# Loads of two adjacent slabs, a split ring freed in three parts, and two turns moved back, in a hybrid decoder layer on eight cores

**Trace summary.** The page is one execution under the profiler, slowest core; times in us unless marked ns, Lnnn a source line. Parts: engine busy times, 40 slices in busy tenths (PEclk is TensorE's granted clock), DMA queues, the critical chain, the costliest instruction groups (busy, mean ns, idle before and its releaser), DMA issues.

```text
span 511.2 us, 6560 instructions; the slowest of 8 cores (505.3 to 511.2 us)
## 1 busy us (share of the span) xinstructions
PE 470.3 (92%) x2205; PEld 266.5 (52%) x2205; DVE 184.4 (36%) x213; ACT 182.9 (36%) x232; POOL 50.0 (10%) x65
## 2 busy tenths in 40 slices
PE   0999998999799999999999999999999999986664
PEld 0775665555366556556556556348888633321110
DVE  1897472754493732631441024461110110110101
ACT  2883548738557561250250122443321100020100
POOL 1470222303122120000000000000000000000000
PEclk9999999899899999999999999999999999999999
DMA  6999997688669789989789899999999999999994
GB/s 182 350 334 327 295 303 252 173 255 255 205 218 297 247 226 287 347 274 292 262 228 310 263 307 345 286 333 340 343 311 335 337 334 312 332 349 305 339 346 155
DMA packets 41952, 148.14 MB, mean 290 GB/s; under 512 B 4800, under 2 KB 5952, under 8 KB 41920
## 3 DMA queue, kind: packets, MB, share of 16 engines
q1 hardware_dynamic: 40912, 146.80, 89.5%
q10 hardware_dynamic: 1008, 0.92, 0.7%
HBM read 147.18 MB, written 0.52 MB: 289 GB/s over the span
## 4 chain that ended last, share of the span: by engine, by line
PE 76%; DMA 9%; SPq 6%; ACT 4%; issue 2%; DVE 2%; ACTq 0%; DVEq 0%
PE bank L611 27%; PE bank L601 12%; PE bank L602 10%; PE bank L603 10%; SPq L508 6%; DMA own_stage<-w_slabs 4%; DMA stage<-w_slabs 3%; PE bank L624 3%; PE bank L637 3%; PE bank L626 3%; PE bank L625 3%; DMA stage<-xT 2%; PE bank L652 1%; PE bank L719 1%; ACT L881 1%
## 5 line engine op out<-in xcount | busy, mean ns | idle before, releaser
L601 PE MATMUL bank<-act,w_hl 128*128 128x512 f32 x256 | 104.2, 407 | 13.7 <-DVE act L951 13.7
L602 PE MATMUL bank<-act,w_hl 128*128 128x512 f32 x256 | 100.6, 393 | 0.0
L603 PE MATMUL bank<-act,w_hl 128*128 128x512 f32 x256 | 100.4, 392 | 0.0
L611 PE MATMUL bank<-stage,x_own 128*64 128x512 f32 x376 | 91.3, 615 | 0.0
L601 PEld LDWEIGHTS bank<-act,w_hl 128*128 128x128 f32 x256 | 48.5, 189 | 46.4 <-issue 37.1
L943 DVE TENSOR_TENSOR w_hl<-stage,w_hl 128x1024 fp32r<-128x1024 f32 x35 | 44.7, 1287 | 41.8 <-ACT w_hl L775 41.5
L603 PEld LDWEIGHTS bank<-act,w_hl 128*128 128x128 f32 x256 | 48.5, 189 | 10.6
L602 PEld LDWEIGHTS bank<-act,w_hl 128*128 128x128 f32 x256 | 48.6, 190 | 9.3 <-issue 0.2
L611 PEld LDWEIGHTS bank<-stage,x_own 128*64 128x64 f32 x376 | 24.5, 139 | 46.9 <-issue 46.9
L775 ACT CAST w_hl<-stage 128x1024 fp32r<-128x1024 f32 x35 | 36.1, 1039 | 29.2 <-DMA stage<-w_slabs 21.0
L1018 DVE SCALAR_TENSOR_TENSOR xc<-xr_pad,cols,xc 128x512 f32<-128x512 f32 x32 | 25.7, 804 | 3.9 <-DVE xr_pad L1009 1.4
(11 more groups left out here) (220 smaller groups left out, 523.3 us busy)
## 6 DMA issues: line engine op xcount, KB each, us to landing
stage<-w_slabs SPq DMA_DIRECT2D x166, 512.0 KB, 8.9
late_stages<-w_slabs SPq DMA_DIRECT2D x29, 512.0 KB, 16.8
lru_stages<-w_slabs SPq DMA_DIRECT2D x20, 512.0 KB, 12.0
ring_stages<-w_slabs SPq DMA_DIRECT2D x12, 512.0 KB, 18.4
tok_stage<-w_slabs SPq DMA_DIRECT2D x9, 512.0 KB, 12.4
stage<-xT SPq DMA_DIRECT2D x8, 512.0 KB, 14.2
probs_stages<-w_slabs SPq DMA_DIRECT2D x8, 512.0 KB, 16.0
soft_stages<-w_slabs SPq DMA_DIRECT2D x6, 512.0 KB, 19.6
```

The costliest lines, as they stand in the source:

```text
L601: pe.matmul(dst, hi, act[:, k, 0, :], start=k == 0, stop=False)
L602: pe.matmul(dst, hi, act[:, k, 1, :], start=False, stop=False)
L603: mm = pe.matmul(dst, lo, act[:, k, 0, :], start=False, stop=k == KC - 1)
L611: mm = pe.matmul(dst[a * OWN:(a + 1) * OWN, :], own, slab[:, a * SEQ:(a + 1) * SEQ], start=k == 0, stop=last)
```

**Starting point.**

| | us |
|---|---|
| runs shown | 513.73, 514.15, 514.47 (median 514.15) |
| the profiled execution | 512.75 |
| its span, slowest core (7) | 511.2 |
| spans of the eight cores | 505.3 to 511.2 |
| mean granted TensorE clock, cores 0 to 7 | 0.990, 0.994, 0.996, 0.984, 0.995, 0.993, 0.988, 0.992 |
| PE busy (core 7) | 470.3 (92%) |
| VectorE, ScalarE, GpSimd busy | 184.4, 182.9, 50.0 |
| moved by DMA | 148.14 MB, mean 290 GB/s |

**Computes.**

```python
proj = einsum('bsd,de->bse', rms_norm(x, norm_g), w_in)
q, k, v, g_attn, xr, g_lru, m_attn, m_lru = split(proj)      # 5 parts of 1024, ... the last two of 2048
ya = moba_attention(norm(q), norm(k), v) * silu(g_attn)      # 8 heads of 128, causal, blocks of 256
yb = rg_lru(causal_conv(xr)) * silu(g_lru)                   # gated linear recurrence over the tokens
merged = sigmoid(m_attn) * (ya @ w_up_attn) + sigmoid(m_lru) * (yb @ w_up_lru)
x = x + merged @ w_out
pg = sigmoid(rms_norm(x, ple_norm_g) @ w_ple_gate + b_ple_gate)
x = x + (p @ w_ple) * pg
```

**Change tried.**

**Loads of two.** `LOADS` becomes a list of loads of one or two items, made by `make_loads`. From w = 149 on (eight before the first rows slab) loads come in pairs into two slots that lie beside each other in memory, as one DMA of 8 KB a partition: 58 pairs (54 of weights, 4 of rows slabs), 116 slabs, and the last three slabs one by one. Two rows slabs of a pair come ahead of the v slabs between them. For this the weights lie in a second tensor, `w_pairs`, and `x_rows` by pairs; tensors in SBUF are laid out anew, so that `tok` lies behind `stage`, `own` behind `lru` and `x1g` behind `merged`. SP waits for both slots' last slabs. A pair counts on the semaphore of its first slot.

**The ring by parts.** The six slots on the split ring open two at a time, when the rows slab that used that part last is used: `ring1` after slab 170, `ring2` after 173, `ring0` after 176.

**The turns.** gl_turn goes from behind slab 26 to behind slab 31, q_turn from behind 47 to behind 50. With q_turn the area `tok` opens later: its first load is slab 65, where it was slab 63.

```diff
-LOADS = ([("w", 0), ("x", 0), ("w", 1)] + [("x", i) for i in range(1, XT_SLABS // 2)] + [("w", 2), ("w", 3)]
-         + [("x", i) for i in range(XT_SLABS // 2, XT_SLABS)] + [("w", w) for w in range(4, NW)])
-LOAD_OF = {what: i for i, what in enumerate(LOADS)}
+PAIRS_FROM = ROWS_AT[0] - 8
+def make_loads():
+    first = ([("w", 0), ("x", 0), ("w", 1)] + [("x", i) for i in range(1, XT_SLABS // 2)] + [("w", 2), ("w", 3)]
+             + [("x", i) for i in range(XT_SLABS // 2, XT_SLABS)])
+    loads = [(item,) for item in first + [("w", w) for w in range(4, PAIRS_FROM)]]
+    loads += [(("w", w), ("w", w + 1)) for w in range(PAIRS_FROM, ROWS_AT[0], 2)]
+    for i in range(0, XT_SLABS, 2):
+        loads.append((("w", ROWS_AT[i]), ("w", ROWS_AT[i + 1])))
+        for k in range(0, 4, 2):
+            v = PAIR * (i - 1) + k
+            if v >= 0:
+                loads.append((("w", V_AT[v]), ("w", V_AT[v + 1])))
+    last = NW - 2 - (NW - V_AT[KC - 2]) % 2
+    loads += [(("w", w), ("w", w + 1)) for w in range(V_AT[KC - 2], last, 2)] + [(("w", w),) for w in range(last, NW)]
+    return loads
+LOADS = make_loads()
+LOAD_OF = {item: i for i, load in enumerate(LOADS) for item in load}
+assert sorted(LOAD_OF) == sorted([("w", w) for w in range(NW)] + [("x", i) for i in range(XT_SLABS)])
+SINGLES = [load for load in LOADS if load[0][0] == "w" and len(load) == 1]
+PAIRS = [load for load in LOADS if len(load) == 2 and SLABS[load[0][1]][0] != "rows"]
+ROWS_PAIRS = [load for load in LOADS if len(load) == 2 and SLABS[load[0][1]][0] == "rows"]
...
+RING_OF = {SPLIT_NO[ROWS_AT[i]] % SPLITS: ROWS_AT[i] for i in range(XT_SLABS - SPLITS, XT_SLABS)}
 AREAS = [("stage", STAGES, None, None), ("lru", 3, YB_AT, None), ("late", 8, LAST_HALF, None),
          ("merged", 1, LAST_UNIT, GROUP_END[GROUP_OF["ua", 0]]), ("x1g", 1, LAST_UNIT, GROUP_END[GROUP_OF["out", 0]]),
          ("own", 1, GROUP_END[GROUP_OF["ma", 1]], None), ("soft", 2, SOFT_AT + 2, None),
-         ("probs", 4, ROWS_AT[XT_SLABS - 1], None), ("ring", 6, ROWS_AT[XT_SLABS - 1], None),
-         ("px", 2, V_AT[KC - 1], None), ("tok", 1, later(GROUP_END[GROUP_OF["q", 0]], 10), None)]
+         ("probs", 4, ROWS_AT[XT_SLABS - 1], None), ("ring0", 2, RING_OF[0], None),
+         ("ring1", 2, RING_OF[1], None), ("ring2", 2, RING_OF[2], None),
+         ("px", 2, V_AT[KC - 1], None), ("tok", 1, later(GROUP_END[GROUP_OF["q", 0]], 16), None)]
...
-    for i, (what, n) in enumerate(LOADS):
+    for i, load in enumerate(LOADS):
+        what, n = load[0]
         while waiting and (waiting[0][2] is None or what == "w" and n > waiting[0][2] + len(last_in)):
             area, count, _, _ = waiting.pop(0)
             last_in.update({(area, j): None for j in range(count)})
-        retired = {area for area, _, _, until in AREAS if until is not None and what == "w" and n > until}
-        free = [s for s in last_in if s[0] not in retired]
-        taken = min(free, key=lambda s: -1 if last_in[s] is None else last_in[s])
-        slot_of.append(taken)
-        before.append(last_in[taken])
-        last_in[taken] = i
+        retired = {area for area, _, _, until in AREAS if until is not None and what == "w" and load[-1][1] > until}
+        age = {s: -1 if last_in[s] is None else LOAD_OF[last_in[s]] for s in last_in if s[0] not in retired}
+        if len(load) == 2:
+            at = min((s for s in age if BESIDE.get(s, (s[0], s[1] + 1)) in age),
+                     key=lambda s: max(age[s], age[BESIDE.get(s, (s[0], s[1] + 1))]))
+            taken = [at, BESIDE.get(at, (at[0], at[1] + 1))]
+        else:
+            taken = [min(age, key=lambda s: age[s])]
+        for item, s in zip(load, taken):
+            slot_of[item], before[item], last_in[s] = s, last_in[s], item
     return slot_of, before, last_in
-SLOT, BEFORE, LAST_LOAD = assign_slots()
-SLOTS = sorted(set(SLOT))
-LOADED = [16 * SLOT[:load + 1].count(SLOT[load]) for load in range(len(LOADS))]
+BESIDE = {("stage", STAGES - 1): ("tok", 0), ("lru", 2): ("own", 0), ("merged", 0): ("x1g", 0)}
+SLOT, BEFORE, LAST_ITEM = assign_slots()
+LOAD_SLOT = [SLOT[load[0]] for load in LOADS]
+SLOTS = sorted(set(LOAD_SLOT))
+LOADED = [16 * LOAD_SLOT[:i + 1].count(LOAD_SLOT[i]) for i in range(len(LOADS))]
...
-            at(later(e, 8), "q_turn")
+            at(later(e, 14), "q_turn")
         if kind == "gl":
-            at(later(e, 6), "gl_turn")
+            at(later(e, 12), "gl_turn")
...
-        stage = sb("stage", [P, STAGES, SLAB])
+        with nc.sbuf_tensor("stages", [P, STAGES + 1, SLAB], F32) as stages:
+            pass
+        sb("stage", [P, STAGES, SLAB])
+        with nc.sbuf_tensor("tok", [P, 2, SEQ], F32) as tok:
+            pass
+        sb("tok_stage", [P, SLAB])
...
+        def slots_at(item, count):
+            area, i = SLOT[item]
+            i += {"tok": STAGES, "x1g": 1, "own": 3, "ring1": 2, "ring2": 4}.get(area, 0)
+            at = {"stage": stages, "tok": stages, "late": late_stages, "merged": mx_stages, "x1g": mx_stages,
+                  "probs": probs_stages, "px": px_stages, "soft": soft_stages, "lru": lru_stages,
+                  "own": lru_stages}.get(area, ring_stages)
+            return at[:, i:i + count, :].rearrange("p c n -> p (c n)")
...
-            for i, (what, n) in enumerate(LOADS):
-                area, number = SLOT[i]
-                if BEFORE[i] is None and number == 0:
+            for i, load in enumerate(LOADS):
+                what, n = load[0]
+                for area in (SLOT[item][0] for item in load if BEFORE[item] is None and SLOT[item][1] == 0):
...
-                    if area in ("probs", "ring"):
+                    if area == "probs":
                         sy.wait_ge(slab_used, ROWS_AT[XT_SLABS - 1] + 1)
+                    if area.startswith("ring"):
+                        sy.wait_ge(slab_used, RING_OF[int(area[-1])] + 1)
...
-                if BEFORE[i] is not None:
-                    before, m = LOADS[BEFORE[i]]
+                for before, m in (BEFORE[item] for item in load if BEFORE[item] is not None):
...
+                elif load in ROWS_PAIRS:
+                    src = x_rows[ROWS_PAIRS.index(load)]
                 else:
-                    src = x_rows[SLABS[n][1]] if SLABS[n][0] == "rows" else w_slabs[W_ROW[n]]
-                sy.dma_start(slot(i), src).then_inc(loaded[SLOT[i]], 16)
+                    src = w_pairs[PAIRS.index(load)] if load in PAIRS else w_slabs[SINGLES.index(load)]
+                sy.dma_start(slots_at(load[0], len(load)), src).then_inc(loaded[LOAD_SLOT[i]], 16)
```

More of the change, by code:

```diff
@@ L113 @@
 LAST_HALF = SLABS.index(("unit", len(UNITS) - 1, 0))
-W_ROW = {w: i for i, w in enumerate(w for w in range(NW) if SLABS[w][0] != "rows")}
 SPLIT_SLABS = [w for w in range(NW) if SLABS[w][0] in ("unit", "rows")]
@@ L286, with layer @@
 TAKE_BY_DVE = [g for g in range(len(GROUPS)) if g not in TAKE_BY_ACT]
[L289 removed]
+def layer(nc, w_slabs, w_pairs, x_rows, xT, x_own_in, pT_own, cols_in, bias_in, w_gates_in, valid_in, out):
     ctx = ExitStack()
@@ L320, in layer @@
         px_stages = sb("px_stages", [P, 2, SLAB])
-        with nc.sbuf_tensor("x_own", [P, KC, OWN], F32) as x_own:
-            pass
-        own_stage = sb("own_stage", [P, SLAB])
         with ExitStack() as area:
@@ L341, in layer @@
         s_own = sb("s_own", [P, SEQ])
-        lru_stages = sb("lru_stages", [P, 3 * SLAB + 2])
+        sb("lru_pad", [P, 2])
+        with nc.sbuf_tensor("lru_stages", [P, 4, SLAB], F32) as lru_stages:
+            pass
+        sb("lru_stage", [P, 3, SLAB])
+        with nc.sbuf_tensor("x_own", [P, KC, OWN], F32) as x_own:
+            pass
+        sb("own_stage", [P, SLAB])
         r_s, i_s, a_s, m_s = (scratch[:, i, :] for i in range(4))
@@ L366, in layer @@
         mask = valid
-        with nc.sbuf_tensor("tok", [P, 2, SEQ], F32) as tok:
-            pass
-        tok_stage = sb("tok_stage", [P, SLAB])
         q_own = sb("q_own", [P, HEADS, OWN])
@@ L395, in group_bank, with slot @@
             return bank[2 + g % 2]
-        def slot(load):
-            area, i = SLOT[load]
-            if area == "lru":
-                return lru_stages[:, i * SLAB:(i + 1) * SLAB]
-            if area in ("merged", "x1g", "own", "tok"):
-                return {"merged": merged_stage, "x1g": x1g_stage, "own": own_stage, "tok": tok_stage}[area][:, :]
-            return {"stage": stage, "late": late_stages, "probs": probs_stages, "ring": ring_stages,
-                    "px": px_stages, "soft": soft_stages}[area][:, i, :]
+        def slots_at(item, count):
[5 more added lines that the diff above has]
+            return at[:, i:i + count, :].rearrange("p c n -> p (c n)")
+        def slot(item):
+            return slots_at(item, 1)
         loaded = {s: sem(f"loaded_{s[0]}{s[1]}") for s in SLOTS}
@@ L447, in wait_freed, with wait_item @@
                 engine.wait_ge(slab_used, w + 1)
+        def wait_item(engine, item):
+            i = LOAD_OF[item]
```

(21 more changed lines are left out.)

35 lines of the change are left out of this document (16 added, 19 removed).

**Predicted.** PE's pace until about 290 us, then a load stream at 332 GB/s, was taken to bound the kernel. Gains 0+2.5+1.0+1.8 = 5.3 us from 512.75 give 507.45, plus 1.4 for the median: 508.8 us, range 504.5 to 513.0.

**After the run.** Faster: a run takes 1.6% less time than it did.

The changed kernel runs in **505.77 us** (median of four runs, 503.94 to 506.55) where the kernel before ran in 513.94 beside it: ratio 0.984, with a 95% interval of 0.981 to 0.987, so 8.2 us faster. The forecast was 508.8, 5.3 us faster, with a range of 504.5 to 513.0. The profiled execution took 503.94 us. The new functions move the lines: L611 of before is L651 now, L652 is L692, L719 is L759, `xc_lo` (L577) is L617, and SP's loads (L508) are L548.

What follows compares the result with a forecast made beforehand.

Steps and rivals of the forecast that it cites:

- What bounds the kernel: Two pieces in series: until about 290 us PE's pace sets the loads, then one stream of loads at 332 GB/s.
- the edge beyond which I wanted to be called wrong: In the load stream: the prediction is wrong if the rate leaves 325 to 340 GB/s.
- the 440 us that I had named: Near the end: the prediction is wrong if PE now waits for loads before 440 us.
- gl_turn: At gates(2): the 1.94 us wait becomes one of 2.0 us; 0 taken, between -1.9 and 1.65 us by the clock.
- q_turn: At gates(5): they start earlier, after a new wait of 1.9 us; gain 2.5 us taken, bounds 0.8 and 2.5.
- Rival (2): At the moved turns: waits only move and the slowest core slows after each; 512.4 us, chance 0.14.
- (a): Around 322 us: slab 160 issued before SP's wait for the last scores; gain 1.0 us, between 0 and 1.1.
- (b): Split ring freed in three parts: engines already at 1.00, so nothing, but it covers what pairs wait for.
- (c): On SP: 58 fewer instructions issued; SP is not late, so nothing.
- (d): Load stream with 8 KB rows: rate up 1%, gain 1.8 us, with 2.5% either way for the range.
- Rival (3): Load stream: packets do cost, so it runs at 349 GB/s and pairs give 9 us; 501.4 us, chance 0.08.
- rival (4): Stream from 296 us: two cores with 8 KB rows hinder each other more at the memory; 520 us, chance 0.09.

Runs made afterwards that it cites:

- third set: Last set of runs, beside the kernel before (515.0 us); it holds after_again, rows4k_again and ring_whole; the changed kernel's ratio there is 0.9874.
- pairs_only: The changed kernel with both turns and the opening of `tok` put back where they were: 507.35 us, 0.9905 of the kernel before.
- turns_only: The kernel before with only the two turns moved and `tok` opened later, loads still single: 510.06 us, 0.9957 of the kernel before.
- rows4k_one: The changed kernel with each pair still one DMA of 1 MB, but rows of 4 KB: 509.42 us, 0.9952 of the kernel before.
- ring_whole: The changed kernel with the split ring's six slots opened together after slab 176, as before: 510.22 us, 0.9908 of the kernel before.
- rows4k_two: The changed kernel with each pair loaded by two DMAs of 512 KB with 4 KB rows: two runs, 509.39 and 509.77 us, no ratio.
- rows4k_again: The changed kernel with one DMA a pair and 4 KB rows, run again beside after_again: 513.50 us, 0.9967 of the kernel before.
- after_again: The changed kernel itself, unaltered, run again beside the kernel before: 508.65 us, 0.9874 of the kernel before.

**Why the prediction was right, and where it was off.**

The direction and the stated range held, and so did the picture of two pieces in series. The measured 505.77 us lies just below the forecast's own range of 506.5 to 510.5: the gain was 8.2 us where 5.3 was forecast (6.5 in the third set). By the steps of the sum:

- **What bounds the kernel** held. Every core gained before the late slots what PE gained, and behind them what the stream gained. The engines stayed at 1.00 behind 340 us, at 339 GB/s (the forecast was 335, and 340 the edge beyond which I wanted to be called wrong, which pairs_only reached), and PE's first wait for a load behind 320 us on core 6 is this one, at 466 us, well behind the 440 us that I had named:

```profile
466.64 1.94 PE L651 MATMUL bank<-ring_stages,x1g 128*64 128x512 f32 x8 [0.81 <-DMA ring_stages<-w_pairs]
```

In the table, turns_only moved late and the time, and pairs_only stream and the time; the 1.6 us by which the stream of rows4k_one is shorter than that of turns_only did not show.
- **gl_turn, 0 taken, -1.9 to 1.65**: the waits moved as worked out (1.98 us for 2.0), and the clock behind it came out both ways. Core 7 kept 2.4 GHz after the new wait and its late stretch shrank by 4.2 us, which is 2.5 + 1.65. Core 1 fell to the lower clock (granted 0.59, its twelve matmuls 4.13 us for 2.80) and won 0.9 in all, about 2.5 - 1.9. Cores 0, 1, 3 and 4 fell (3.45 to 4.13 us), cores 2, 5, 6 and 7 did not (2.79 to 2.80). Before the change it had been cores 0, 3, 6 and 7 that fell, so which core gains is not foreseen by the sum.
- **q_turn, 2.5**: 1.94 us for 1.9, with no core falling behind it; the four cores whose clock at gl_turn was alike before and after won 2.5 to 2.8 us. Rival (2), waits that only move, had the right picture and the wrong price: together the two turns gave 2.2 us in time.
- **(a) the gap at the scores, 1.0**: 0.94 to 0.99 of 20 us, 1.0 us of stream. SP issued a pair at 310.23 before it stood at the wait till 321.04.
- **(b) the ring by parts, "nothing, but it covers what pairs wait for"**: the first half of this was wrong. I read the engines' 1.00 in the kernel before, where single loads found single slots. With pairs and the old ring, SP issues one pair in some 7 us, twice, where a pair's transfer is 3.1 us, and the engines fall to 0.58 on core 1 (ring_whole); the median was 1.6 us longer, just within what the intervals leave open. The part of the change that I costed at nothing keeps the engines at 1.00 under the pairs.
- **(c) fewer issues, nothing**: rows4k_two has the issues back, and its two runs took what rows4k_one took.
- **(d) the rate, 1.8 us taken: this is the term that was mis-sized.** With the same plan and the same size of DMA, 4 KB rows give 332 GB/s and 8 KB rows 340; the stream is 3.8 us shorter (rows4k_one against pairs_only), and in the third set 3.9, with 4.9 us in time. The argument behind the 1.8 us fell with it: that the 416 GB/s of a core whose neighbours had finished prove that sharing, and not the packets, sets the pace. They show that sharing costs more, not that more packets cost nothing. Rival (3) had the direction, at more than twice its size (9.2 us for 3.8).
- **The three slow slices**, which rival (4) took for no matter of row length, are where the first profiles differ. The same windows of core 7, before and after:

```profile
370.00:385.00 15.00, 15.00 (x116) 12.19 (x114) 2.45 (x2) 4.15 (x6) 0.00 (x0) 1.00 1.00 309
385.00:415.00 30.00, 29.18 (x214) 19.22 (x212) 2.38 (x4) 3.34 (x5) 0.00 (x0) 1.00 1.01 338
415.00:430.00 15.00, 15.00 (x74) 5.23 (x72) 1.75 (x3) 1.17 (x2) 0.00 (x0) 1.00 1.00 313
```

```profile
370.00:385.00 15.00, 15.00 (x113) 12.23 (x112) 1.23 (x1) 3.68 (x5) 0.00 (x0) 1.00 1.01 341
385.00:415.00 30.00, 29.18 (x203) 17.63 (x203) 2.75 (x4) 3.66 (x6) 0.00 (x0) 0.98 1.00 340
415.00:430.00 15.00, 15.00 (x72) 5.08 (x70) 1.38 (x2) 0.85 (x2) 0.00 (x0) 0.97 0.99 330
```

As means over the eight cores, the kernel before moved 308, 312 and 311 GB/s in 370 to 385, 415 to 430 and 460 to 475 us, and the changed kernel 339, 335 and 341. In 340 to 370, 385 to 415 and 430 to 460 us the two are alike: 343, 340 and 342 before, 342, 338 and 343 after. So in these two profiles the 4 KB rows lose their time in three stretches, with the engines at 1.00, and hardly any outside them. In the pair of runs with the same plan the stretches show too: rows4k_one moved 322 and 315 GB/s in 370 to 390 and 420 to 435 us against 342 and 329 of pairs_only, and 337, 338 and 340 against 343, 338 and 343 in the three stretches around them, so two thirds of the difference lie in 35 of 130 us. In the third set it looks otherwise: in windows of 10 us rows4k_again goes from 321 to 337 GB/s and after_again from 331 to 343, and no stretch stands out.

What a packet costs as a mean over the stream can be worked out three times. A pair of 1,048,576 bytes takes 3.16 us at 331.5 GB/s and 3.08 at 340.5. The 4 KB rows are 128 packets more, 8 on each of 16 engines, so 0.08 us is 10 ns a packet. In the third set (328 and 336 GB/s) it is 3.20 - 3.12 = 0.08 us, 10 ns. With 2 KB rows (314 against 338) it is 3.34 - 3.10 = 0.24 us for 24 packets, 10 ns. A 4 KB packet takes 4,096 x 16 / 332 = 197 ns of its engine, so this is 5% of it, half of which the 8 KB rows save. It is a mean and not a mechanism: a fixed price of every packet would show as much between the slow stretches as in them, and there the first two profiles show none and the runs with the same plan a third of the difference. In every run the number of packets changes together with the length of the piece that is read from memory at a time, so no run tells these two apart, and the cause below the row's length stays open.

DMA: Bandwidth & Descriptors of the Trainium skill (Why small descriptors are slow) says that each packet has a small fixed overhead inside the engine, and works it out for a descriptor of 256 bytes. The runs agree in so far as more packets took more time, here at 2 and 4 KB; that it is this overhead, they do not show. The same page of the Trainium skill (Rules for kernel authors) asks for at least 1 MiB per DMA, which I had weighed for rival (3). rows4k_one met that and gained nothing by it: here the measurement decides for the row, not the DMA.

Where the 2.9 us above the forecast come from: 2 us are the rate. The rest is within what sets of runs differ in: in the third the whole gain was 6.5 us. In the first profile the slowest core stood 3.1 us above the mean of the spans before (511.2 over 508.1) and 1.1 after (502.4 over 501.3); why the cores ended closer together was not tested.

**What to carry to other kernels.**

Where a stream of loads runs with its engines at 1.00, count its packets as well as its bytes: lengthening the rows was worth, as a mean over the stream, some 10 ns for each packet saved on each engine here, even with other cores sharing the memory, and a larger DMA with the same rows was worth nothing. Ask of every slow slice in a rate what it would take for it to go, before calling it noise: here the gain in rate of the first two profiles lay in three of them. A share of 1.00 in the kernel before says that slots suffice for the loads as they are, not for larger ones (0.58 in ring_whole); look for the moment at which two adjacent slots come free. A wait that is moved behind other work comes back at the next thing in order that depends on the same engine, so find what is late there (here two copies ahead of the convolution's split) and move that too.

**What the runs showed of the hardware.**

- PE's clock did not set the end of a stream bound by loads. In the first profile of the changed kernel core 1 had a mean granted clock of 0.92 from 340 to 490 us, and its PE was busy 146.5 of the 150 us; core 4 had 0.97 and 139.0 us, and both moved 339 GB/s at a share of 1.00.

```profile
340.00:490.00 150.00, 146.48 (x800) 78.15 (x798) 15.33 (x19) 23.50 (x34) 0.00 (x0) 0.92 1.00 339
```

- The three low slices of before (311, 312 and 305 GB/s), some 45 us apart, come again with 4 KB rows in rows4k_one behind 340 us, where the slices are 12.7 us (325 and 324, 303 and 307); with the 8 KB rows of the changed kernel none of its last twelve full slices is under 333. That they follow the count of packets is how they look, but no run was made to show it.

```profile
GB/s 229 337 308 341 307 280 254 220 246 258 257 150 315 256 231 306 336 266 295 233 279 285 270 326 336 305 340 334 345 325 324 337 348 303 341 343 338 307 344 113
```

- The time from issue to landing says little of the rate: the profile's page has a median of 16.8 us for the 29 single slabs into the late slots before and of 22.3 for the 11 pairs into them now, while the stream went from 332 to 339 GB/s.
